# Memory tiles with places of their own, an undecayed query in the scan, and scan work moved to GpSimd

## What was changed

1. Memory: each of the eight scaled tiles gets a place of its own (`MR`, in `arow`, `w_mean` and `w_rstd`) in place of the two rotating `sqs` buffers; two tiles follow each of the query projections 1 to 4 (before: two, three, three after projections 1, 3 and 4).
2. Query: `scan_v`'s weights hold the query undecayed, copied by ScalarE (`q_copy`); the decay broadcast on TensorE, its exponential on ScalarE and the multiplication on GpSimd go. One step `decays` makes, for all heads, the columns `exp(gcum)` per token and the chunk-end decays.
3. Outputs: `scan_out` scales by that column: first outputs by four ScalarE copies of 64x128; second outputs by four ScalarE copies into a buffer aside (`arow`'s halves) and one GpSimd sum, but for step 7 of direction 0, which VectorE scales and adds.
4. Keys: the backward direction's `tail_keys` become one GpSimd multiplication in place of four ScalarE copies. `before` keeps GpSimd's operations in order.

```diff
-                for hs, ks in (((1,), (0, 1)), ((2, 3), (2, 3, 4)), ((4,), (5, 6, 7))):
-                    for h in hs:
-                        yield from headnorm(h, 256, "qn", Q[h])
-                    srcm.extend((yield from scaled_memory(0, MN, f0, ks)))
+                for h in range(1, 5):
+                    yield from headnorm(h, 256, "qn", Q[h])
+                    for k in (2 * h - 2, 2 * h - 1):
+                        srcm.append((yield from scaled_memory(0, MN, MR, f0, k)))
...
-            def scaled_memory(l, MN, need, ks=range(KD)):
-                srcm = []
-                for k in ks:
-                    t_, free, i = sqs.get()
-                    u = new()
-                    yield "mem_scale", u, l, k, t_[:, 0:L], free
-                    t = yield from dual(t_[:, 0:L], *MN[k], [("mem_scale", u)] + need)
-                    sqs.give(i, t)
-                    srcm.append((*MN[k], [t]))
-                return srcm
+            def scaled_memory(l, MN, raw, need, k):
+                u = new()
+                yield "mem_scale", u, l, k, raw[k], need
+                t = yield from dual(raw[k], *MN[k], [("mem_scale", u)] + need)
+                return (*MN[k], [t])
...
# TensorE
-            def q_decay(h, d, b, free, e, efree):
+            def decays(b, free):
                 w.all(free, done)
                 gates_ready()
-                r = 32 * d + h
-                pe.matmul(b, P("ident")[:, r:r + 1].broadcast_to([128, 128]), R1, start=True, stop=True).then_inc(*sig("qd", h, d))
+                for d in range(2):
+                    o = 0 if d else 63
+                    for h in range(4):
+                        r = 32 * d + h
+                        pe.matmul(b[:, 32 * d + 8 * h:32 * d + 8 * h + 8], P("ident")[:, r:r + 1].broadcast_to([128, 128]), R1[:, o:512:64], start=True, stop=True)
+                for c in range(8):
+                    p, t, _ = chunk(c)
+                    ins = pe.matmul(b[64 - 64 * p:128 - 64 * p, 64 + 8 * t:72 + 8 * t].rearrange("p (d h) -> p d h", d=2), R1[:, 64 * c:64 * c + 64],
+                                    P("ident")[:, 0:64].rearrange("p (d r) -> p d r", d=2)[:, :, 0:4], start=True, stop=True)
+                ins.then_inc(*sig("tg3"))
...
# ScalarE
-                act.activation(e, b, ACTF.Exp).then_inc(*sig("qde", h, d))
+            def decays(b, free):
+                w.wait_ge(*done("tg3"))
+                act.activation(colG, b[:, 0:96], ACTF.Exp).then_inc(*sig("decays"))
+
+            def q_copy(h, d):
+                w.wait_ge(*done("z", 3))
+                w.wait_ge(*done("gram", h))
+                act.activation(WQ[d][h][:, :, 64:192], QK[h].rearrange("p (t n) -> p t n", t=4), ACTF.Copy).then_inc(*sig("qe", h, d))
...
-                if not again:
-                    w.wait_ge(*done("sw", s, d))
-                    w.wait_ge(*done("wk", 3, 1))
-                    act.activation(o_tok[t][other, :], bank[other, :], ACTF.Copy).then_inc(*sig("o", s, d, also=("o_first", 2 * t + p), by="o_act"))
+                if again and apart is None:
+                    return
+                w.wait_ge(*done("sw", s, d))
...
+                to = o_tok[t] if apart is None else apart
+                for h in range(4):
+                    n = slice(128 * h, 128 * h + 128)
+                    ins = act.activation(to[other, n], bank[other, n], ACTF.Copy, scale=cE4[other, t, d, h:h + 1])
...
# VectorE
-                if again:
+                if again and apart is None:
...
-                    dve.tensor_tensor(o_tok[t][other, :], o_tok[t][other, :], bank[other, :], ADD).then_inc(*sig("o", s, d, by="o_dve"))
+                    for h in range(4):
+                        n = slice(128 * h, 128 * h + 128)
+                        ins = dve.scalar_tensor_tensor(o_tok[t][other, n], bank[other, n], cE4[other, t, d, h:h + 1], o_tok[t][other, n], MUL, ADD)
...
# GpSimd
-                pool.tensor_copy(egl[:, d, h, :], e[:, o:512:64]).then_inc(*sig("egl", h, d))
-                w.wait_ge(*done("egl", h, d))
-                pool.tensor_tensor(WQ[d][h][:, :, 64:192], QK[h].rearrange("p (t n) -> p t n", t=4), e.rearrange("p (t n) -> p t n", t=4), MUL).then_inc(*sig("qe", h, d))
+            def tail_keys(s, kt, need, before):
...
+                pool.tensor_tensor(k4, t4, cT4[rows, t, 1, :].unsqueeze(2).broadcast_to([64, 4, 128]), MUL).then_inc(*sig("dk", s, 1, by="dk_pool"))
+                w.wait_ge(*done("dk", s, 1))
+
+            def scan_out(s, d, bank, again, apart, free, before):
+                if apart is not None:
...
+                    w.wait_ge(*done(*before))
+                    w.wait_ge(*done("os", s, d))
+                    w.wait_ge(*done("o_first", 2 * t + p))
+                    pool.tensor_tensor(o_tok[t][other, :], o_tok[t][other, :], apart[other, :], ADD).then_inc(*sig("o", s, d, by="o_pool"))
+                    w.wait_ge(*done("o", s, d))
```

More of the change, by code:

```diff
@@ L147 @@
     "moments": "ln_mean ln_pos ln_var cf_mean cf_q cf_pos",
-    "even_turn": "tg1 tg2 kvt",
+    "even_turn": "tg1 tg2 tg3 kvt",
     "columns_dve": "ca cb",
-    "columns_act": "ct cb_exp",
+    "columns_act": "ct cb_exp decays",
     "pads": "pad ypad",
@@ L153 @@
     "sd": "sd hsd",
-    "gdn_mm": "gram grow ut qd lva lvb uv wk",
+    "gdn_mm": "gram grow ut lva lvb uv wk",
     "scan_mm": "sw kv so",
     "gdn_dve": "dm de_min at mm lvp tu ub uw",
-    "gdn_act": "de_exp utc qde ust wt",
-    "gdn_pool": "de mm_e u_off u egl qe",
+    "gdn_act": "de_exp utc qe ust wt",
+    "gdn_pool": "de mm_e u_off u",
     "even_act": "conv_in qkv glu_s sz",
@@ L323, in sm @@
             return small[:, small_at[0] - n:small_at[0]]
-        nega, scratch, colA, colT, colB, colG, wi, mx8, cs = (sm(n) for n in (1, 1, 64, 32, 32, 64, 16, 16, 16))
+        nega, scratch, colA, colT, colB, colG, wi, mx8, cs = (sm(n) for n in (1, 1, 64, 32, 32, 96, 16, 16, 16))
         cA4 = colA.rearrange("p (t q h) -> p t q h", t=4, q=4)
@@ L328, in build @@
         cB4 = colB.rearrange("p (t q h) -> p t q h", t=4, q=2)
-        egl = colG.rearrange("p (d h c) -> p d h c", d=2, h=4)
+        egl = colG[:, 0:64].rearrange("p (d h c) -> p d h c", d=2, h=4)
+        cE4 = colG[:, 64:96].rearrange("p (t d h) -> p t d h", t=4, d=2)
         mods = [sm(144).rearrange("p (i m s) -> p i m s", i=9, s=2) for _ in range(2)]
@@ L481, in dual @@
                 yield "dual", u, raw, hi, lo, need, eng
+                if eng == "pool":
+                    pos["pool_before"] = ("dlo", u)
                 return "dlo", u
@@ L518, in acc @@
                     yield "acc_" + eng, u, dst[:, 0:self.n], src, copy, need
+                    if eng == "pool":
+                        pos["pool_before"] = ("acc", u)
                     return [("acc", u)]
@@ L1078, in prep @@
                         yield from turned()
+                    yield CUT
                     for d in range(2):
[L1080 to L1085, removed]
+                        yield "q_copy", h, d
                     yield CUT
@@ L1097, in gate_cols_ @@
                     banks.give(bi, ("ct",))
+                    b, free, bi = banks.get()
+                    yield "decays", b, free
+                    banks.give(bi, ("decays",))
                 first_head = prep(0)
@@ L1194, in decayed_keys @@
                     kt, kfree, ki = KTL.get()
-                    yield "tail_keys", s, kt, kfree + fs
+                    yield "tail_keys", s, kt, kfree + fs, pos["pool_before"]
+                    pos["pool_before"] = ("dk", s, 1)
                     return kt, ki
@@ L1221, in own @@
                         banks.give(both[d][2], ("own", chunk_order[d][s]))
+                pos["pool_before"] = ("u", 3, 1)
                 keys = yield from decayed_keys(0)
@@ L1226, in even_mixer @@
                 scan_banks, taken_banks = [], {}
+                aside = Rot([arow[:, 0:512], arow[:, 512:1024]])
                 for s in range(8):
@@ L1244, in even_mixer @@
                         c = chunk_order[d][s]
-                        yield "scan_out", s, d, bank, c in seen
-                        banks.give(bi, ("o", s, d), ("vn", s, d))
+                        apart = c in seen and (s, d) != (7, 0)
+                        if apart and (d == 0 or s == 7):
+                            ot, ofree, oi = aside.get()
+                        yield "scan_out", s, d, bank, c in seen, ot if apart else None, ofree + fs if apart else [], pos["pool_before"]
+                        if apart:
+                            pos["pool_before"] = ("o", s, d)
+                        banks.give(bi, ("os" if apart else "o", s, d), ("vn", s, d))
+                        if apart and d:
+                            aside.give(oi, *(("o", s, i) for i in range(2)))
                         seen.add(c)
@@ L1460, in odd_mixer @@
                 MN = [(R(23808 + i * 256, 256), R(25856 + i * 256, 256)) for i in range(8)]
```

(65 more changed lines are left out.)

## The program it belongs to

```python
# one direction; the backward one runs on flipped inputs, and both outputs are added
diff = gcum[..., :, None] - gcum[..., None, :]
decay = jnp.where(tril, jnp.exp(jnp.where(tril, diff, 0.0)), 0.0)
attn_intra = jnp.where(tril, jnp.einsum('nbhik,nbhjk->nbhij', qc, kc) * decay, 0.0)
k_tail = kc * jnp.exp(g_last[..., None] - gcum)[..., None]

def step(S, inp):
    q_i, u_i, w_i, at_i, gc_i, gl_i, kt_i = inp
    v_new = u_i - w_i @ S
    o = (q_i * jnp.exp(gc_i)[..., None]) @ S + at_i @ v_new
    S = S * jnp.exp(gl_i)[..., None, None] + jnp.swapaxes(kt_i, -1, -2) @ v_new
    return S, o
...
mn = rmsnorm(mem, mem_norm_g)
km, vm = jnp.split(jnp.einsum('bmd,dc->bmc', mn, w_mem_kv), 2, axis=-1)
```

## Where the time went without the edit

| | |
|---|---|
| time, median of 3 runs (lowest to highest) | 2598.1 us (2596.03 to 2599.52) |
| profiled execution: its time, its span | 2601.5 us, 2599.7 us |
| busy in the span: TensorE, VectorE, ScalarE, GpSimd | 2500.6 (96%), 1729.0 (67%), 1219.4 (47%), 659.7 us (25%) |
| granted TensorE clock, mean | 0.985 |
| chain that ended last, by engine | PE 78%, DVE 10%, ACT 5%, issue 3%, POOL 2%, DMA 1% |

### One profiled run, no edit

The page is one execution under the profiler, slowest core; times in us unless marked ns, Lnnn a source line. Parts: engine busy times, 40 slices in busy tenths (PEclk is TensorE's granted clock), DMA queues, the critical chain, the costliest instruction groups (busy, mean ns, idle before and its releaser), DMA issues.

```text
span 2599.7 us, 42985 instructions
## 1 busy us (share of the span) xinstructions
PE 2500.6 (96%) x16456; PEld 2175.5 (84%) x16456; DVE 1729.0 (67%) x3440; ACT 1219.4 (47%) x2307; POOL 659.7 (25%) x598
## 2 busy tenths in 40 slices
PE   8999999998889999999999998999999999999998
PEld 6788887876777888888888887889998889998998
DVE  5896587998777786455864446666664576746766
ACT  4333326651254433325333325755555577555684
POOL 0111122012114111112111113031135543655435
PEclk9999999998989999999999999999999999999999
DMA  6664552220002564343553432237644444544444
GB/s 265 205 207 146 169 172 65 82 74 2 3 9 81 190 201 144 134 142 105 190 178 111 166 126 90 89 125 238 192 153 146 138 154 143 166 146 143 153 137 146
DMA packets 119324, 359.05 MB, mean 138 GB/s; under 512 B 13136, under 2 KB 15312, under 8 KB 118736
## 3 DMA queue, kind: packets, MB, share of 16 engines
q1 hardware_dynamic: 78800, 282.89, 32.4%
q10 hardware_dynamic: 40320, 73.42, 8.9%
HBM read 355.20 MB, written 1.05 MB: 137 GB/s over the span
## 4 chain that ended last, share of the span: by engine, by line
PE 78%; DVE 10%; ACT 5%; issue 3%; POOL 2%; DMA 1%; SPq 0%; ACTq 0%; DVEq 0%; POOLq 0%
PE ps L1958 22%; PE ps L1961 22%; PE ps L1959 21%; DVE spl L2562 1%; PE ps L2022 1%; DVE big L2780 1%; ACT spl L2316 1%; DVE big L2586 1%; DVE work L2586 1%; PE ps L2215 1%; PE ps L1983 1%; PE ps L1985 1%; PE ps L1984 1%; PE ps L2252 1%; POOL spl L3038 1%
## 5 line engine op out<-in xcount | busy, mean ns | idle before, releaser
L1958 PE MATMUL ps<-bigr,spl 128*128 128x256 f32 (+1 forms) x3846 | 1307.1, 340 | 16.8 <-DVE spl L2562 8.6
L1961 PE MATMUL ps<-bigr,spl 128*128 128x256 f32 (+1 forms) x3846 | 1288.7, 335 | 3.5 <-POOL bigr L3043 3.2
L1959 PE MATMUL ps<-bigr,spl 128*128 128x256 f32 (+1 forms) x3846 | 1286.3, 334 | 0.0
L2562 DVE TENSOR_TENSOR spl<-ring,spl 128x512 fp32r<-128x512 f32 x838 | 659.6, 794 | 556.0 <-ACT spl L2316 551.9
L2316 ACT ACTIVATE spl<-ring 128x512 fp32r<-128x512 f32 x1024 | 630.6, 627 | 662.8 <-PE ps L1961 553.3
L1958 PEld LDWEIGHTS ps<-bigr,spl 128*128 128x128 f32 x3846 | 731.4, 190 | 110.2 <-issue 13.1
L1961 PEld LDWEIGHTS ps<-bigr,spl 128*128 128x128 f32 x3846 | 731.3, 190 | 83.6 <-POOL bigr L3043 10.3
L1959 PEld LDWEIGHTS ps<-bigr,spl 128*128 128x128 f32 x3846 | 731.9, 190 | 73.5 <-issue 1.7
L3043 POOL TENSOR_TENSOR bigr<-work,bigr 128x512 fp32r<-128x512 f32 (+1 forms) x196 | 204.2, 1045 | 943.1 <-ACT bigr L2320 942.8
L3038 POOL TENSOR_TENSOR spl<-ring,spl 128x512 fp32r<-128x512 f32 x186 | 251.7, 1354 | 277.4 <-ACT spl L2316 277.0
L2320 ACT ACTIVATE bigr<-work 128x512 fp32r<-128x512 f32 (+1 forms) x224 | 117.0, 525 | 286.9 <-DVE work L2646 190.8
(11 more groups left out here) (312 smaller groups left out, 2374.9 us busy)
## 6 DMA issues: line engine op xcount, KB each, us to landing
ring<-w_stream SPq DMA_DIRECT2D x512, 512.0 KB, 3.3
big<-w_stream ACTq DMA_DIRECT2D x280, 256.0 KB, 3.2
big<-w_stream SPq DMA_DIRECT2D x16, 512.0 KB, 10.5
X<-x_t SPq DMA_DIRECT2D x2, 1024.0 KB, 15.6
cst<-consts SPq DMA_DIRECT2D x1, 1537.5 KB, 9.7
X<-mem_t SPq DMA_DIRECT2D x1, 1024.0 KB, 5.9
out_t<-X SPq DMA_DIRECT2D x8, 128.0 KB, 2.1
prm<-params SPq DMA_DIRECT2D x1, 252.5 KB, 2.9
```

The lines of the kernel that those rows point to most:

```text
L1958: pe.matmul(out, hi, x[0], start=k == 0, stop=False)
L1959: pe.matmul(out, lo, x[0], start=False, stop=False)
L1961: finish(pe.matmul(out, hi, x[1], start=False, stop=k == nk - 1), tile, key if k == nk - 1 else None)
L2562: dve.tensor_tensor(lo_half(h), raw_half(h), hi_half(h), SUB).then_inc(*sig("lo", h, by="lo_dve"))
```

## Expected

TensorE was taken to bound the kernel as a whole, but to wait in the three places changed. Savings of 6, 3 and 4 us sum to 13: 2598 - 13 = 2585 us, between 2574 and 2594.

## On the chip

New time over old: 0.9937, so faster.

The changed kernel took 2581.39 us (median of five runs, 2576.99 to 2588.09), against 2598.23 us before: a ratio of 0.9937, with a 95% interval of 0.9925 to 0.9948. Run again later beside the experiments it took 2586.58 us (four runs, 2581.32 to 2589.11), against 2598.86: 0.9950, 0.9933 to 0.9967. All nine runs together have a median of 2585.56 us. The spread of the same kernel, 12 us, is a part of the result.

A forecast was written before the change was run, and what follows sets the result against it.

The forecast's parts named there:

- Memory, 6 us: Odd layer's scaled memory tiles: a place per tile removes 4.4 us of idle time and 1 to 3 of half-rate work.
- Levels, 3 us: Level loop: broadcasts (8.9 us) leave TensorE, eight multiplications leave GpSimd; most of the saving is slack, 3 us counted.
- Scan, 4 us: Scan: half of the decayed keys and five of six second sums go to GpSimd; start and VectorE-bound end gain 4 us.
- GpSimd's multiplications: Level loop: eight multiplications of 1.40 us each come off GpSimd, counted within the 3 us.
- The way to end slower: Scan outputs: two-hop sums put 2.3 us before each of six; 14 us lost, 2608 us; chance of slower 0.06.

## Review

### Why the prediction was right, and which of its terms were not

The forecast was 2585 us, made up of 6 us from the memory, 3 from the levels of the triangular inverse and 4 from the scan. The kernel took 2581.39 us in five runs and 2586.58 in four later ones. The way and the size were right. The terms were less so: the levels gave about 3 us more than was counted, net, and the scan about 3 less, so that it is partly luck that the sum came out.

- **The main cause of the outcome: in the levels TensorE has less to do, and in the memory stretch it waits less; the scan gave little on balance.** The levels became 9.9 and 10.8 us shorter in two profiles, of which a later start takes back 3.2 and 4.9. With the old chain of the query's decay (broadcast, exponential, multiplication) put back into them, the changed kernel took 2591.40 us, 5.8 more than the 2585.56 us of all its nine runs. The kernel before with the memory part alone took 2593.84 us, 5.0 less than before. The scan holds two terms that nearly cancel. With its work taken off GpSimd again the changed kernel took 2590.59 us, 5.0 more; but its outputs now have to be scaled, and as a whole the changed scan was hardly shorter than the old one.

- **Memory, 6 us: right.** One free buffer made scale, high part and low part a serial chain of 1.72 us per tile, and TensorE idled for 4.4 of 10 us at a granted clock of 0.66. With a place per tile the stretch up to the odd layer's scores became 5.0 us shorter in the kernel with this part alone, 5.5 and 6.6 us in the changed one, and 4.3 to 6.6 in all eight profiles that have it.

- **Levels, 3 us: mis-sized.** The step that failed was to call most of the saving slack because VectorE was busy for 36.62 of 40 us and TensorE for only 33.25. That was read from one window. Over the whole stage, from the first level product to the first state product of the scan, TensorE was the fuller of the two: 107.16 of 132 us, against VectorE's 104.30. The stage shrank from 132.2 to 122.3 and 121.4 us while TensorE's idle time stayed at 25 us, so that what came off was TensorE's busy time; 6.7 us of the broadcasts had stood in the stage. Against that stand the new columns, 2.6 us of TensorE ahead of the levels. The net is 6 to 7 us.

- **What each part of the levels' saving was worth is not settled.** Putting the broadcasts back on TensorE made the stage 2.0 us longer, and putting the multiplications back on GpSimd 2.2, no more than profiles of the same work differ by. Both, with ScalarE's exponential between them, made it 4.9 longer, or 5.6 with GpSimd's small copies too. These figures are low, because the granted clock was 0.92 in the levels of all four kernels, against 0.88 to 0.90 in three profiles of the changed levels, and TensorE's other work took about 3 us less. An estimate, which counts that other work alike in every kernel, gives 4.7, 4.6 and 6.9 us. The two profiles with the old levels stand 7.1 and 9.0 above the changed ones by it. So by the estimate little was slack, and the chain explains all but 2 us or less; but no run holds the clock fixed.

- **GpSimd's multiplications were charged to the wrong engine.** They were taken for relief of GpSimd, 1.40 us each. What they cost was VectorE's time, and through it TensorE's. The convolution's taps in the levels took 52.7 us before, 47.2 and 47.7 in the changed kernel, and 51.6 with the multiplications back; TensorE then idled for 29.2 us of the levels in place of 25. In the kernel before, with the broadcasts there as well, it had idled for 24.8. Two taps beside two multiplications took 3.51 us, where two taps alone took 1.41. The Trainium skill, page "SBUF — State Buffer", section "SBUF: two separate sides", says that VectorE and GpSimd share a pair of ports as "an exclusive lock, not a bandwidth split", taken for a whole instruction by whichever starts first, and that a VectorE operation with two SBUF inputs is among those concerned, against a GpSimd operation that reads SBUF. The trace agrees: the taps read two tensors in SBUF and waited, while VectorE's level updates, which read one of their tensors from PSUM, kept 0.67 to 0.69 us beside GpSimd.

- **Scan, 4 us: mis-sized.** It went from 57.2 to 53.2 and 56.8 us in two profiles of one kernel, with mean granted clocks of 0.94 and 0.83 there. In six profiles of kernels that share the changed scan it took 56.5 us in the mean (53.2 to 58.6), against 57.0 and 57.2 with the old one. So the gain was nearer to 1 us than to 4. Two larger terms under it were not split: scaling the outputs made the scan 4.0 us longer (61.2 us with the scan's work off GpSimd, against 57.2 before, one profile each), and GpSimd's share takes it out again (2.6 to 8.0 us).

- **The way to end slower did not come true.** It priced the two hops of a second output, over ScalarE and GpSimd, at 2.3 us each on the path, and counted six of them where the change sends five that way. They took four copies of 0.355 us and one sum of 1.27; how much of that stood on the path was not measured. Doing the same outputs on VectorE, four operations of 0.347 us each, with all keys on ScalarE, was slower: 2590.59 against 2585.56 us.

### What to carry to other kernels

Where two engines alternate in a chain and both are some 80% busy, don't write a saving on one off as slack because the other looks fuller in one window: sum both over the whole stage, and see whether the idle time or the busy time changed. When work is put back to find its price, compare the granted clock of the stage as well as its length; here a clock of 0.92 in place of 0.88 to 0.90 hid an estimated 3 us. Before work is put on GpSimd or taken from it, compare the mean and the longest durations of VectorE's SBUF-to-SBUF operations beside it, for that is where its price showed here. A transfer chain through one rotating buffer shows as a fixed period with each engine waiting for the next; a place per tile removed it here. And read each term of a forecast by itself: a right sum can hide two wrong terms.

### What was not expected of the hardware

- A tap of 0.74 us, begun while a GpSimd operation of the same 128x512 size ran, took up to 1.79 us in the kernel before. The holding up goes both ways: GpSimd's multiplication of 1.26 us took 1.79 when a tap was under way, as the timeline of the changed kernel with the old decay chain put back shows (L3128 are the multiplications, L2824 the taps):

```profile
649.18 1.26 POOL L3128 TENSOR_TENSOR big<-big,cst 128x512 f32<-128x512 f32 x1 [3.44 <-ACT work L2465]
649.46 1.52 DVE L2824 SCALAR_TENSOR_TENSOR big<-big,prm 128x512 f32<-128x512 f32 x1
...
651.24 2.41 DVE L2824 SCALAR_TENSOR_TENSOR big<-big,prm 128x512 f32<-128x512 f32 x2
651.31 1.79 POOL L3128 TENSOR_TENSOR big<-big,cst 128x512 f32<-128x512 f32 x1 [0.87 <-ACT work L2465]
```

- One kernel's scan stage differs by 3.6 us between two executions with the granted clock of TensorE (0.94 and 0.83 in the mean). The kernel's nine runs spread over 12 us, and 23 runs of the kernel before over 8 us. A change of 2 us in one of its stages is read from several profiles or not at all.
